# First mixer of a two-block network: attention in pairs of heads, mLSTM by head and direction, modulation beside them

**Profiler page.** How to read it: one execution, slowest core, us unless ns; L and a number is a source line. 1 busy time by engine, 2 the same in 40 slices (tenths; PEclk the granted TensorE clock), 3 DMA queues, 4 the chain that set the end, 5 groups by cost and what they waited for, 6 DMA issues and landing times.

```text
span 2776.8 us, 36160 instructions
## 1 busy us (share of the span) xinstructions
PE 2222.0 (80%) x16272; PEld 1569.8 (57%) x16272; DVE 949.5 (34%) x1460; ACT 737.1 (27%) x1101; POOL 97.3 (4%) x139
## 2 busy tenths in 40 slices
PE   5978886666666776666657999777899999999999
PEld 3744444222222352222224987775798897976997
DVE  3544444000000240000004444464544544445543
ACT  3321112000000120000004445323544544455543
POOL 2000000000000000000000100000010010000010
PEclk8977787888888988878888999888899999999999
DMA  7266425999999829999997553211455555544542
GB/s 273 76 212 212 152 91 235 424 428 427 428 427 428 359 89 428 428 428 428 427 428 266 183 197 125 75 62 62 146 173 191 177 174 191 201 157 138 169 167 106
DMA packets 196442, 679.28 MB, mean 245 GB/s; under 512 B 7952, under 2 KB 101296, under 8 KB 171456
## 3 DMA queue, kind: packets, MB, share of 16 engines
q1 hardware_dynamic: 191744, 664.49, 61.8%
q0 software_dynamic: 2496, 7.24, 0.8%
q10 hardware_dynamic: 2048, 5.24, 0.5%
HBM read 675.90 MB, written 1.05 MB: 244 GB/s over the span
## 4 chain that ended last, share of the span: by engine, by line
PE 57%; DMA 30%; DVE 7%; ACT 4%; issue 1%; SPq 1%; ACTq 0%; DVEq 0%
PE ps L253 41%; DMA ring<-in_w_exp_down 14%; DMA ring<-in_w_exp_gate 13%; PE ps L2291 2%; PE ps L760 2%; PE ps L1691 2%; PE ps L1678 2%; PE ps L590 1%; DMA ring<-in_ffn_wgu 1%; DVE ring_r L657 1%; ACT ring_r L648 1%; DMA ring<-in_w_mod 1%; PE ps L599 1%; PE ps L600 1%; ACT seam_SQ L480 1%
## 5 line engine op out<-in xcount | busy, mean ns | idle before, releaser
L253 PE MATMUL ps<-HH,ring_r 128*128 128x256 f32 x2720 | 542.1, 284 | 14.2 <-ACT dif_KT L2766 6.6
L253 PEld LDWEIGHTS ps<-HH,ring_r 128*128 128x128 f32 x2720 | 440.9, 191 | 17.5 <-ACT dif_KT L2766 6.8
L1678 PE MATMUL ps<-ring,XS 128*32 128x256 f32 x4096 | 297.0, 441 | 163.4 <-DMA ring<-in_w_exp_gate 118.0
L657 DVE TENSOR_TENSOR ring_r<-ring,ring_r 128x2048 fp32r<-128x2048 f32 (+2 forms) x152 | 325.6, 2183 | 220.4 <-ACT ring_r L648 220.3
L1678 PEld LDWEIGHTS ps<-ring,XS 128*32 128x32 f32 x4096 | 137.9, 123 | 350.9 <-DMA ring<-in_w_exp_gate 176.1
L253 PE MATMUL ps<-HL,ring_r 128*128 128x256 f32 x1136 | 322.3, 284 | 0.0
L648 ACT ACTIVATE ring_r<-ring 128x2048 fp32r<-128x2048 f32 (+2 forms) x152 | 268.7, 1818 | 186.9 <-PE ps L253 117.6
L1691 PE MATMUL ps<-ring,AT 128*32 128x512 f32 x1024 | 178.9, 836 | 161.5 <-DMA ring<-in_w_exp_down 154.5
L1817 ACT ACTIVATE SG<-ps 128x256 f32<-128x256 f32 x32 | 12.3, 383 | 845.2 <-PE ps L1678 845.2
L253 PEld LDWEIGHTS ps<-HL,ring_r 128*128 128x128 f32 x1136 | 217.7, 192 | 0.4 <-issue 0.2
L1766 DVE TENSOR_TENSOR AA<-SG,ps 128x256 f32<-128x256 f32 x32 | 13.5, 421 | 528.5 <-PE ps L1678 521.9
(11 more groups left out here) (509 smaller groups left out, 2982.4 us busy)
## 6 DMA issues: line engine op xcount, KB each, us to landing
ring<-in_w_exp_gate SPq DMA_DIRECT2D x64, 2048.0 KB, 26.2
ring<-in_w_exp_up SPq DMA_DIRECT2D x64, 2048.0 KB, 27.0
ring<-in_w_exp_down SPq DMA_DIRECT2D x64, 2048.0 KB, 26.3
ring<-in_ffn_wgu SPq DMA_DIRECT2D x88, 1024.0 KB, 7.7
ring<-in_w_mod SPq DMA_DIRECT2D x24, 2048.0 KB, 8.0
ring<-in_ffn_wd SPq DMA_DIRECT2D x20, 2048.0 KB, 7.8
ring<-in_odd_w_in SPq DMA_DIRECT2D x12, 2048.0 KB, 7.9
ring<-in_even_w_in SPq DMA_DIRECT2D x6, 2048.0 KB, 7.8
```

What stands on the lines that cost most here:

```text
L253: ins = e.matmul(out, l, r, start=start and i == 0, stop=stop and i == n - 1, skip_group_check=True)
L657: v.tensor_tensor(lo[:, c], s[:, c], hi[:, c].bitcast(F32), ALU.subtract).then_inc(*E.up("split_dve", name, q))
L1678: ins = e.matmul(self.GU[which][32 * j:32 * j + 32, :], self.XS[:, 4 * hk + k, 32 * n:32 * n + 32], W[:, k, 256 * j:256 * j + 256], start= ...
```

**Old kernel.**

- time, median of 3 runs: 2769.48 us (2765.77 to 2776.97)
- the profiled execution: time, span: 2779.01 us, 2776.8 us
- PE, PEld busy: 2222.0 us (80%), 1569.8 us (57%)
- DVE, ACT, POOL busy: 949.5 us (34%), 737.1 us (27%), 97.3 us (4%)
- DMA moved: 679.28 MB, mean 245 GB/s
- granted TensorE clock, mean: 0.892
- chain of waits that ended last: PE 57%, DMA 30%, DVE 7%, ACT 4%

**Reference program.**

```python
def even_mixer(h_lat, h_ctx, ctx_out, w_in, w_out, g_qn, g_kn, w_conv, b_gate, g_hn):
    ...
        qa = rmsnorm(qa.reshape(Bn, n, A_HEADS, A_HEAD_DIM), g_qn)
        ka = rmsnorm(ka.reshape(Bn, n, A_KV_HEADS, A_HEAD_DIM), g_kn)
    ...
    qa_l = apply_rope(qa_l, cos, sin)
    ka_l = apply_rope(ka_l, cos, sin)
    o_a = attend_blocks(qa_l, jnp.concatenate([ka_c, ka_l], axis=1), jnp.concatenate([va_c, va_l], axis=1))
    h_c, ctx_states = mlstm_bidir(*mc, (st0, st0))
    h_l, _ = mlstm_bidir(*ml, ctx_states)
    y = jnp.concatenate([o_a, mlstm_out(h_l, ob_l)], axis=-1) @ w_out
    ...

def adaln(cond, w, b):
    m = jax.nn.silu(cond) @ w + b
    return m.reshape(cond.shape[:-1] + (1, 6, D_MODEL))

def first_block(...):
    for i in range(DEPTH):
        m_lat = adaln(c, w_mod[i], b_mod[i])
        ...
        x = x + m_lat[..., 2, :] * y
        h = modulate(x, g_norm2[i], m_lat[..., 3, :], m_lat[..., 4, :])
        x = x + m_lat[..., 5, :] * ec_moe(h, w_router[i], w_exp_gate[i], w_exp_up[i], w_exp_down[i])
```

**Patch.** Query and key norms, rotations and their transposes move out of the attention stream into a new stream that is interleaved with the row projections, in batches over all tokens (all keys, then all queries). Attention then runs in eight units of one token tile and one pair of heads, the two heads of a pair on the two halves of the array: two score products, one maximum over both, two exponentials, eight transposes, eight value products of 128 columns. The mLSTM becomes one stream of eight units (head, direction), with chunk-end terms of all heads formed once in the gate stage, one broadcast of 256 columns per unit instead of 512, and the three state products together. The modulation stream multiplies block n before it sums block n - 1, its row copies move from DVE to ACT, and a helper spreads its steps over eight rounds. The mLSTM normalization runs head by head inside the stream; the output projection takes six of eight terms first, and the last two when head 3 is ready. The order of two input projections, the order of the ring slots and the wait of the first expert loads change too.

```diff
+    def spread(self, program):
+        for _ in range(8):
+            yield
+            for _ in range(3):
+                next(program, None)
+                yield
...
     def pe_rest(self, e, w):
         E = self.S.E
-        for i, blk in self.blocks[4:]:
-            yield from self.pe_block(e, w, i, blk)
+        rest = self.rest()
+        for at in range(len(rest) + 1):
+            if at < len(rest):
+                n, (i, blk) = rest[at]
+                self.pe_products(e, w, n, (1, 7))
+            if at:
+                n, (i, blk) = rest[at - 1]
+                w.wait_ge(E.at("mod_act", "row", n))
+                self.pe_sums(e, n)
+            yield
         for which in range(2):
-            self.pe_gate(e, w, 0, which, (7,), E.at("mod_dve", "column", 23))
+            self.pe_gate(e, w, 0, which, (1, 7), E.at("mod_dve", "column", 6 * which + 5))
             yield
...
     def act_rest(self, a, w):
-        for _ in self.blocks[4:]:
-            yield
-            yield
+        S, E = self.S, self.S.E
+        for n, _ in self.rest():
+            w.wait_ge(E.at("mod_pe", "product", n), E.at("mod_pe", "turned", n - 2))
+            a.activation(S.PR[:, n % 2, :], S.B.of("mod", n), ACT.Copy).then_inc(*E.up("mod_act", "row", n))
+            yield
+        yield
         for which in range(2):
             self.act_gate(a, w, 0, which)
...
+        return (2816, 16), (1280, 512), (768, 512), (512, 256), (0, 512), (1792, 512), (2304, 512)
...
-        in_turn(self.pe_rows(e, w), self.pe_gates(e, w))
-        in_turn(self.pe_attention(e, w), self.pe_lane(e, w, 0), self.pe_lane(e, w, 1), self.mod.pe_rest(e, w))
-        for part in range(2):
-            if part:
-                self.S.pe_columns(e, w, "even_pe", ("hm",), halves(self.HM()), 4, (0, 1, 2, 3), ev, E.at("even_dve", "hm"))
-                w.wait_ge(*S.columns_done("even_dve", "even_act", ("hm",), 4))
-            for half, t in ((0, 0), (0, 1), (1, 0), (1, 1)) if part == 0 else ((0, 0), (1, 0), (0, 1), (1, 1)):
-                W = S.R.of(("out", half)).rearrange("p (k n) -> p k n", k=8)
-                if part == 0:
-                    ps, free = B.take((4, 5, 6, 7), ("out", half, t), ("even_dve", "gated", half, t))
-                    w.wait_ge(*(E.at(*f) for f in free), S.R.loaded(("out", half)), E.at("att_dve", "out", 7))
-                ins = mm(e, B.of("out", half, t), [(self.MT[:, k, t * 128:(t + 1) * 128], W[:, k, :]) for k in range(4 * part, 4 * part + 4)],
-                         part == 0, part == 1)
-                ins.then_inc(*(E.up("even_pe", "out", half, t) if part else E.up("even_pe")))
+        in_turn(self.pe_rows(e, w), self.pe_gates(e, w), after_steps(8, self.pe_turned(e, w)))
+        in_turn(self.pe_lanes(e, w), self.pe_attention(e, w), self.mod.spread(self.mod.pe_rest(e, w)))
+        W = [S.R.of(("out", half)).rearrange("p (k n) -> p k n", k=8) for half in range(2)]
+        for t, ids in ((0, ((1, 7), (1, 7))), (1, ((0,), (3,)))):
+            for half in range(2):
+                ps, free = B.take(ids[half], ("out", half, t), ("even_dve", "gated", half, t))
+                w.wait_ge(*(E.at(*f) for f in free), S.R.loaded(("out", half)), E.at("lane_act", "hmt", 2), E.at("att_act", "out", 6))
+                self.pe_out(e, half, t, W, (4, 5, 6, 0, 1, 2), True, False).then_inc(*E.up("even_pe"))
+            if t == 0:
+                self.pe_hm(e, w, 3)
+        for t in range(2):
+            for half in range(2):
+                w.wait_ge(E.at("att_act", "out", 7), E.at("lane_act", "hmt", 3))
+                self.pe_out(e, half, t, W, (3, 7), False, True).then_inc(*E.up("even_pe", "out", half, t))
                 E.alias("even_pe", "used", ("out", half))
+    def pe_out(self, e, half, t, W, ks, start, stop):
+        r = slice(t * 128, (t + 1) * 128)
+        return mm(e, self.S.B.of("out", half, t), [((self.MT[:, k, r] if k < 4 else self.HM[:, k - 4, r]), W[half][:, k, :]) for k in ks], start, stop)
...
+    def pe_attention(self, e, w):
+        S, E, B = self.S, self.S.E, self.S.B
+        U = self.units()
+        w.wait_ge(*self.turned())
+        for n in range(9):
+            if n < 8:
+                t, p = U[n]
+                for u, hp in enumerate(HALF):
+                    ps, free = B.take((4 + u,), ("s", n, u), (("att_dve", "att_act")[u], "pt", n))
+                    w.wait_ge(*(E.at(*f) for f in free))
+                    ins = e.matmul(ps, self.QT[hp, p, t * 128:(t + 1) * 128], self.KT[hp, p // 2, :], start=True, stop=True, skip_group_check=True)
+                ins.then_inc(*E.up("att_pe", "s", n))
+            if n:
+                kv = U[n - 1][1] // 2
+                ob, free = B.take((6,), ("ao", n - 1), ("att_act", "out", n - 1))
+                w.wait_ge(*(E.at(*f) for f in free), E.at("att_dve", "pt", n - 1), E.at("att_act", "pt", n - 1))
                 for c in range(4):
+                    for u, hp in enumerate(HALF):
+                        ins = e.matmul(ob[hp, 0:128], self.VA[:, c, kv * 64:(kv + 1) * 64], self.PT[:, u, c, :], start=c == 0, stop=c == 3,
+                                       skip_group_check=True)
+                ins.then_inc(*E.up("att_pe", "o", n - 1))
+            yield
+            if n == 8:
+                return
+            yield
+            yield
+            w.wait_ge(E.at("att_dve", "p", n))
+            for u in range(2):
+                ps = B.of("s", n, u)
+                for c in range(4):
+                    ins = e.transpose(ps[:, c * 128:(c + 1) * 128], self.rows()[:, u, c * 128:(c + 1) * 128], S.ident)
+            ins.then_inc(*E.up("att_pe", "pt", n))
+            yield
...
+    def pe_lanes(self, e, w):
+        S, E, B = self.S, self.S.E, self.S.B
         R = slice(0, 36)
+        w.wait_ge(*self.gates_ready())
+        for n, (h, d) in enumerate(self.lanes()):
+            order, L = self.lane_order(d), self.lane[n % 2]
+            ps, free = B.take((0,), ("bc", n), ("lane_dve", "st", n))
+            w.wait_ge(*(E.at(*f) for f in free))
+            e.matmul(ps[:, 0:256], self.sel[R, 4 * d + h, :], self.IG[R, 256:512], start=True, stop=True, skip_group_check=True)
+            for oc in (2, 3):
+                r = slice(oc * 128, (oc + 1) * 128)
+                ins = e.matmul(ps[:, 128 * oc:128 * oc + 128], self.QK[:, 4 + h, r], self.QK[:, h, r], start=True, stop=True, skip_group_check=True)
+            ins.then_inc(*E.up("lane_pe", "bc", n))
+            yield
+            ps, free = B.take((2,), ("lkv", n), ("lane_dve", "state", n))
+            w.wait_ge(*(E.at(*f) for f in free), E.at("lane_dve", "kw", n))
+            for c in range(3):
+                at = c // 2
+                ins = e.matmul(ps[:, 129 * at:129 * at + 129], L["KW"][:, c, :], self.V1[:, order[c], h, :], start=c != 1, stop=c != 0,
+                               skip_group_check=True)
+            ins.then_inc(*E.up("lane_pe", "kv", n))
+            yield
+            if n > 2 and n % 2:
+                self.pe_hm(e, w, n // 2 - 1)
+            yield
+            ps, free = B.take((3,), ("num", n), ("lane_act", "ho", n))
+            w.wait_ge(*(E.at(*f) for f in free), E.at("lane_dve", "st", n), E.at("lane_dve", "state", n))
             for c in (2, 3):
+                at = order[c] - 2
+                r = slice(at * 128, at * 128 + 128)
+                ins = mm(e, ps[:, 129 * at:129 * at + 129], [(L["DT"][:, r], self.V1[:, order[c], h, :]), (L["QS"][:, r], L["CS"][:, c - 2, :])])
+            ins.then_inc(*E.up("lane_pe", "num", n))
+            yield
...
-        in_turn(self.dve_rows(v, w), self.dve_gates(v, w))
-        in_turn(self.dve_attention(v, w), self.dve_lane(v, w, 0), self.dve_lane(v, w, 1), self.mod.dve_rest(v, w))
-        HM, sq = self.HM(), self.LF
...
+    def dve_turned(self, v, w):
+        S, E, B = self.S, self.S.E, self.S.B
+        d64 = lambda a: a.rearrange("p (g d) -> p g d", d=64)
+        KA, QA, T1, T2 = self.KA, self.QA, self.T1, self.T2
+        sk, sq = self.stat[:, 32:40], self.stat[:, 48:64]
+        keys, queries = KA[:, :, :, 0, :].rearrange("p t h d -> p (t h) d"), QA.rearrange("p t (h d) -> p (t h) d", d=64)
+        w.wait_ge(E.at("att_act", "sq", 0))
+        v.tensor_reduce(sk, d64(T1[:, 0:512]), AX, ALU.add).then_inc(*E.up("att_dve", "ss", 0))
+        yield
+        w.wait_ge(E.at("att_act", "root", 0))
+        v.reciprocal(sk, sk).then_inc(*E.up("att_dve"))
+        w.wait_ge(E.last("att_dve"))
+        v.tensor_tensor(keys, keys, sk.unsqueeze(2).broadcast_to([128, 8, 64]), ALU.mult).then_inc(*E.up("att_dve"))
+        w.wait_ge(E.last("att_dve"))
+        v.tensor_tensor(keys, keys, self.grow[:, 1:2, :].broadcast_to([128, 8, 64]), ALU.mult).then_inc(*E.up("att_dve", "normed", 0))
+        yield
...
+        SP = self.rows()
+        for n in range(9):
+            if n < 8:
+                w.wait_ge(E.at("att_pe", "s", n))
```

(202 more changed lines are left out.)

420 lines of the change are left out of this document (125 added, 295 removed).

**After the run.** The edit saved 3.2% of the run time.

The change made the kernel faster: 2679.1 us (median of 4 runs, 2675.02 to 2696.14) against 2769.8 us, a ratio of 0.9681 with a 95% interval of 0.9635 to 0.9728, or 91 us.

What follows compares the result with a forecast made beforehand. It took PE's work and waits in the interleaved streams as the bound: 160 us plus 15 us of waits, 59 us less; projections about 7 us longer, tail about 11 us shorter, in sum about 63 us: 2706 us, 2670 to 2740.

Steps and rivals of the forecast that it cites:

- The sum: Whole kernel: stage of the streams 59 us less, projections about 7 us longer, tail about 11 us less; about 63 us saved.
- the saving of work: PE in the streams' stage: paired value and score products save some 20 us, shorter broadcasts about 5 us.
- about half: Attention's value products (23.3 us) and score products (17.4 us), paired on the array's halves, should take about half.
- Which engine: Stage of the interleaved streams: PE ends last most often, busy 55.6 of 70 us at a granted clock of 0.76.
- a stage of 175 us: Interleaved streams: about 160 us of PE work plus about 15 us of waits (from 48 us), 59 us less.
- a higher clock: Streams' stage: a denser PE may be granted more than 0.76, giving more gain; unsized, left to the range.
- The start: Projections before the streams: the norms moved there lengthen them by about 7 us.
- the tail: After the streams, 38 us: loses the gates and the mLSTM's normalization, about 11 us.
- the gain reaches the end nearly whole: From the mixer to the end: an earlier first expert moves all weight loads forward, so the saving survives nearly whole.
- The other side: Three streams wait for one another at 12 steps, 2.6 us each; eight rounds take 250 us, time 2785 us; slower 0.04.

**Why the prediction was right, and why the gain was half as large again.**

The prediction was 2706 us, 2670 to 2740; the kernel went from 2769.8 to 2679.1 us. The sum said 63 us, the measured gain is 91 us.

**The main cause.** In the stage where attention, the mLSTM and the modulation share the engines, the matrix engine stood for 54.6 of 234.1 us before and for 1.4 of 122.5 us after, and its granted clock went from 0.74 to 0.94. The waits were for DVE: 23.6 us in front of the transposes of the probabilities, 22.2 us in front of the mLSTM's state products. The new order leaves whole steps of the other streams between a producer and its consumer. With that distance alone taken away, and the work unchanged, the kernel took 2724.3 us: 45 of the 91 us were lost, the same two waits were back with 15.1 and 6.7 us, and the clock fell to 0.84. So the distance is shown to be worth about half of the gain. That only half of the two waits came back means that something else shortened them too; a candidate is DVE's lighter load (53.0 us in the stage instead of 105.5, part of it moved to ACT), which was not tried alone. Two more parts were put back alone: the heads of a pair run one behind the other cost 21 us, the norms back among the streams 31 us. (The three need not add up; they act on the same waits and the same clock.)

**Less PE work was the smaller part.** The prediction put the saving of work at 25 us, from pairs of heads and shorter broadcasts. Busy time times granted clock in the stage went from 133 to 114 us, which at the clock of before is some 26 us (an estimate): right in sum. The rows, 14.5 us less for the value products, 8.4 us for the score products and 4.4 us for the broadcasts (9.9 to 5.5), come to 27 us, but hold some of the clock's gain. With the heads run one behind the other, at a clock of 0.87 against 0.94, the value products took 16.2 us instead of 8.8 and the score products 19.1 instead of 9.0: "about half" held for the scores and not quite for the values.

In the old order such work was worth less than its length. With three quarters of the value products left out, some 17 us, the kernel before took the same time (ratio 1.0002), although its stage was 12 to 14 us shorter in the profile. With half of the modulation products left out as well, some 45 us of products at the rates of before, it gained 17 us: PE was idle for 56 us as ever, its busy time fell by 22.8 us only, and the clock went down from 0.74 to 0.66.

**Which engine.** That PE ends the waits most often in this stage was right; it is now busy for 121.1 of 122.5 us.

**The step that was mis-sized: a stage of 175 us.** It added 160 us of PE work, at the clock of before, and 15 us of waits. (The 186 and 48 us that it started from were drawn from 70 us of the stage; the whole stage had 179.5 and 54.6.) The waits fell to 1.4 us, not 15, and the busy time to 121 us, not 160: the modulation products, unchanged in number, went from 55.8 to 40.1 us, the state products from 15.6 to 7.5, the transposes from 14.9 to 9.4. That PE might be granted a higher clock was named, and left to the range; it was worth some 32 us (58 us less busy, some 26 of it by less work; an estimate), and belonged in the sum. Part of it goes with the waits that the sum had already removed (with 21.5 us of them back the clock was 0.84), but not all: with the heads unpaired PE stood for 1.8 us only, and the clock was 0.87. The stage lost 112 us where 59 were forecast.

**The start and the tail.** The streams start 7 us later, as forecast, but not for the reason given, so this term came out by luck: with the norms out of the projections they start only 0.65 us earlier. What else delays them (the order of the projections and the larger gate stage are candidates) was not tried. The tail was forecast to lose 11 us and lost 6.1 (37.75 to 31.66).

**Whether the gain reaches the end nearly whole.** Nearly: the mixer's result came 110.7 us earlier, the first wait for expert weights 112.3 us, the profiled span is 103.6 us shorter. (The profiled execution of before was itself 9 us above the median; that is why the profiles differ by more than the medians, 91 us.) Most of what is missing between 112.3 and 103.6 us shows as a new wait where the second block goes from its first feed-forward layer to its mixer; the chain after:

```profile
1554.97 9.81 PE ps L253 x42
...
1564.80 7.77 DMA ring<-in_even_w_in
```

PE's last products end at 1564.8 us and the first weights of the next mixer land 7.8 us later. All four profiles with the new order of ring slots have this wait (7.7 to 7.8 us), none of the four with the old order has it at that place. The order of slots alone was not put back.

**The other side.** That the three streams might wait for one another step by step was a real danger: that is what happens, in part, with the distances taken away, where the stage takes 42 us longer. It did not come about with three rounds of the other streams' steps between a unit's score products and its transposes.

**What to carry to other kernels.**

Where one engine works through several streams in a fixed order, first look at which of its instructions wait, and put the steps of the other streams between them and their producers. While those waits stand, cutting that engine's work may return less than its length (here 17 us for some 45 us of products). In the sum, give a wait of PE a second price besides the idle time: in this stage 21.5 us of waits came with 20.7 us more of busy time for the same products. Then look at what limits next: the DMA engines are now busy for 0.98 of the stage, and the 43 MB that it moves (354 GB/s for 122.5 us) would take some 102 us at the 427 GB/s of the expert stages, an estimate, so not much more than 20 us are left there for a faster PE. And follow a gain to the end: here a new wait of 7.8 us for a load appeared in the second block.

**What the runs showed of the hardware.**

The granted clock of the stage is a mean over stretches at its two levels of 1.2 and 2.4 GHz. It was 0.94 in the kernel after, with 1.4 us of waiting in 122.5; 0.84 with the distances taken away, with 22.9 in 164.7; 0.74 in the kernel before, with 54.6 in 234.1; and 0.66 there with as long waits and less work between them. With the distances taken away no single wait was longer than 2.1 us, and yet the fall can be seen behind them: from 172.30 to 178.06 us PE was busy for 2.08 of 5.76 us, and the transposes that follow (1.97 us) ran at 0.50, the lower level; in the 4 us from 185 the clock was 1.00. From 192.16 us PE was busy for 1.94 of 4.59 us, and the next transposes ran at 0.50 again. The Trainium skill, page "TensorE: Matmul & The Clock Gate", section "HAM oscillation — how this bites in real kernels", describes a kernel whose products come in bursts between waits and whose matrix engine is throttled again between them; this case's traces agree, with waits for DVE instead of DMA.

Waits are not the whole of it. With the heads unpaired the clock was 0.87 although PE was idle for only 1.8 us, and in the kernel after it was 0.66 from 190 to 200 us with PE busy for 9.74 of 10 us, but 1.00 from 250 to 260 us. What lowers it there is open.

Two score products with 64 rows each ran on the two halves of the array in 1.06 us together and in 1.05 us each when apart, a factor of two. The value products, 64 columns each, gained less: 1.02 us in turn between the halves against 1.51 us half by half. The Trainium skill, page "TensorEngine Tiling (Array Packing)", section "Theoretical Speedup", gives up to 2 for either; the rows here agree for the row halves and stay below it for the column halves.
